# Expert stage: the prompt's gate and up matmuls in one block behind the up tiles

## The edit

The prompt's gate matmuls (m = 0) no longer follow G1 but U1, directly ahead of up's (m = 1). Up's results go to the first half of bank `H`, which otherwise holds the transposes of the sample's h. ScalarE's Silu of the prompt's gate moves from U0 to D0 in its program. Up's prompt matmuls wait until the transposes of h's first half have been read, and the transposes of the second half wait until VectorE has read the prompt's up result.

```diff
         H = st.ps("H", [P, 4, P])
+        up_p = H[:, 0:2, :]
...
-            nc.vector.tensor_tensor(h_p[:], out_p2, gs_p[:], ALU.mult).then_inc(s["h_p_made"], 1)
+            nc.vector.tensor_tensor(h_p[:], up_p, gs_p[:], ALU.mult).then_inc(s["h_p_made"], 1)
...
-                    if (p, i) == (U0, 0):
+                    if (p, i) == (D0, 0):
                         act_gate_p(act, e)
...
+            if half:
+                pe.wait_ge(s["h_p_made"], e + 1)
             for k in range(4):
                 mm = nc.tensor.transpose(H[:, k, :], h[:, k * P:(k + 1) * P], C.ident[:])
...
             if m == 1:
-                pe.wait_ge(s["gated_p"], e + 1)
+                pe.wait_ge(s["h_lo_ready"], 2 * e + 1)
...
-                        mm = nc.tensor.matmul(out_p2[j * CAP_P:(j + 1) * CAP_P, p % 2, :], (hT_p if m == 2 else xT_p)[:, k, :],
+                        mm = nc.tensor.matmul((up_p if m == 1 else out_p2)[j * CAP_P:(j + 1) * CAP_P, p % 2, :], (hT_p if m == 2 else xT_p)[:, k, :],
...
-                if p % 2 and not (last and p == D1):
-                    pe_prompt(pe, e, p // 2, first)
+                if p == U1:
+                    pe_prompt(pe, e, 0, first)
+                    pe_prompt(pe, e, 1, first)
+                if p == D1 and not last:
+                    pe_prompt(pe, e, 2, first)
```

## The program it belongs to

```python
def expert_choice_ffn(x, w_r, w_g, w_u, w_d):
    ...
    C = CAPACITY_FACTOR * T // N_EXPERTS        # 2*T/16
    aff = jax.nn.softmax(jnp.einsum('td,de->te', xt, w_r).astype(jnp.float32), axis=-1)
    gate, idx = lax.top_k(aff.T, C)
    xe = xt[idx]
    h = jax.nn.silu(jnp.einsum('ecd,edf->ecf', xe, w_g)) * jnp.einsum('ecd,edf->ecf', xe, w_u)
    ye = jnp.einsum('ecf,efd->ecd', h, w_d) * gate[..., None].astype(x.dtype)
    y = jnp.zeros_like(xt).at[idx.reshape(-1)].add(ye.reshape(-1, D))
```

## The kernel as it stood

| what | value |
| --- | --- |
| time, median of 3 | 2512.78 us (2512.59 to 2515.87) |
| profiled execution: time, span | 2513.66 us, 2512.1 us |
| granted TensorE clock | 0.979 |
| PE busy | 2375.7 us (95%) |
| DVE busy | 1262.3 us (50%) |
| ACT busy | 1024.1 us (41%) |
| POOL busy | 391.1 us (16%) |
| DMA | 346.38 MB, mean 138 GB/s |

### Profiler output for the unedited kernel

One profiled execution on the slowest core, in us unless ns is written; L12 is line 12 of the kernel. 1 busy time (PEld: TensorE's weight loads), 2 busy tenths in 40 slices (PEclk: granted clock), 3 DMA queues, 4 the chain that ended last, 5 costly groups with the idle time before them and its releaser, 6 DMA issues. The chain is left out here.

```text
span 2512.1 us, 55979 instructions
## 1 busy us (share of the span) xinstructions
PE 2375.7 (95%) x24063; PEld 2108.7 (84%) x24063; DVE 1262.3 (50%) x1658; ACT 1024.1 (41%) x1464; POOL 391.1 (16%) x265
## 2 busy tenths in 40 slices
PE   4999989999999999999999999974999999999996
PEld 3888778889999999999999888863888888888885
DVE  4123320003575574584572143355776776776776
ACT  4222131112333433333333211224676676676675
POOL 2231131111111111111011111003111111111111
PEclk9999999999999999999999999996999999999998
DMA  3112232111011011011011442524878878878876
GB/s 121 30 39 84 78 120 80 56 55 35 19 46 45 19 46 45 19 46 39 24 46 62 168 164 89 193 80 184 293 280 308 298 281 308 299 279 309 300 279 251
DMA packets 174647, 346.38 MB, mean 138 GB/s; under 512 B 10624, under 2 KB 102784, under 8 KB 174496
## 3 DMA queue, kind: packets, MB, share of 16 engines
q1 hardware_dynamic: 168160, 322.54, 35.9%
q0 software_dynamic: 6336, 21.63, 3.2%
HBM read 299.58 MB, written 44.56 MB: 137 GB/s over the span
## 5 line engine op out<-in xcount | busy, mean ns | idle before, releaser
L2145 DVE TENSOR_TENSOR ex_w_lo<-ex_raw,ex_w_hi 128x1024 fp32r<-128x1024 f32 x256 | 306.0, 1223 | 135.8 <-ACT ex_w_hi L2137 132.8
L2137 ACT ACTIVATE ex_w_hi<-ex_raw 128x1024 fp32r<-128x1024 f32 x256 | 266.1, 1058 | 58.6 <-PE ex_out L2403 55.8
L226 PE MATMUL hg_proj<-trunk_h_hi,hg_w_hi 128*128 128x320 f32 x864 | 275.1, 318 | 0.0
L228 PE MATMUL hg_proj<-trunk_h_hi,hg_w_lo 128*128 128x320 f32 x864 | 267.6, 310 | 3.3 <-issue 3.3
L227 PE MATMUL hg_proj<-trunk_h_lo,hg_w_hi 128*128 128x320 f32 x864 | 267.6, 310 | 1.2 <-issue 1.2
L2401 PE MATMUL ex_out<-ex_w_hi,ex_x_hi 128*128 128x512 f32 x512 | 205.4, 401 | 2.2 <-DVE ex_x_lo L2163 2.2
L2402 PE MATMUL ex_out<-ex_w_hi,ex_x_lo 128*128 128x512 f32 x512 | 200.3, 391 | 0.0
L2403 PE MATMUL ex_out<-ex_w_lo,ex_x_hi 128*128 128x512 f32 x512 | 200.0, 391 | 0.0
L226 PE MATMUL hg_proj<-trunk_h_hi,trunk_w_hi 128*128 128x320 f32 x544 | 172.5, 317 | 4.5 <-ACTq L248 4.5
L227 PE MATMUL hg_proj<-trunk_h_lo,trunk_w_hi 128*128 128x320 f32 x544 | 169.1, 311 | 0.0
L228 PE MATMUL hg_proj<-trunk_h_hi,trunk_w_lo 128*128 128x320 f32 x544 | 168.9, 310 | 0.0
(11 more groups left out here) (453 smaller groups left out, 5598.1 us busy)
## 6 DMA issues: line engine op xcount, KB each, us to landing
all_raw<-in_w_exp_gate_dram SPq DMA_DIRECT2D x32, 2048.0 KB, 11.5
ex_raw<-in_w_exp_up_dram SPq DMA_DIRECT2D x32, 2048.0 KB, 11.2
ex_raw<-in_w_exp_down_dram SPq DMA_DIRECT2D x32, 2048.0 KB, 17.4
trunk_w_raw<-in_w_in_dram SPq DMA_DIRECT2D x44, 512.0 KB, 4.1
hg_w_raw<-in_w_in_dram SPq DMA_DIRECT2D x18, 512.0 KB, 4.4
ya<-gm_ya SPq DMA_DIRECT2D x8, 640.0 KB, 3.4
m_a<-ma_m SPq DMA_DIRECT2D x8, 640.0 KB, 3.4
yb<-hg_Kt_b SPq DMA_DIRECT2D x8, 640.0 KB, 5.0
```

The lines of the kernel that those rows point to most:

```text
L226: nc.tensor.matmul(out, self.hi[s][:, k, :], x_hi[:, k, c], start=(k == 0), stop=False)
L228: mm = nc.tensor.matmul(out, self.lo[s][:, k, :], x_hi[:, k, c], start=False, stop=(k == KC - 1))
L2137: nc.scalar.activation(w_hi[u % RING][:], src, ACT.Copy).then_inc(s["w_hi_ready"], 1)
L2145: ops.tensor_tensor(w_lo[u % RING][:], src, w_hi[u % RING][:].bitcast(F32), ALU.subtract).then_inc(s["w_lo_ready"], 1)
```

## Timing with the edit

The edit cost 1.7% of the run time.

The changed kernel takes 2555.11 us (2551.96 to 2556.92, 4 runs) against 2512.69 us: ratio 1.017, 95% interval 1.0158 to 1.0183, 42.4 us slower. The forecast was 2528 us, at most 2540.

A forecast was written before the change was run, and what follows sets the result against it. TensorE, busy nearly throughout, was taken to bound the expert stage. The sum was 2512.8 - 5.9 (change-overs) + 20 (waits for h_lo) + 1 (final loads) = 2528 us, range 2512 to 2540.

The forecast's parts named there:

- The change-over between large and small matmuls saves 0.37 us per expert, 5.9 us in all: On TensorE around the prompt blocks: one change-over fewer per expert, 0.37 us times 16 experts, 5.9 us less.
- The gate's Silu and the place of the up result leave no wait behind: At the prompt's gate and up blocks: Silu leaves no wait, since the up result has its own bank.
- The late load makes ScalarE's split hold the h copy: In ScalarE's program: gate load issued 11 us later, so the h copy starts at 2102.1 instead of 2100.82.
- TensorE waits 1.3 us in each of 15 experts, 20 us: On TensorE: h_lo ends at 2103.4, wanted at about 2102.1; 1.3 us wait in each of 15 experts, 20 us.
- The last expert's late final loads cost 1 us: At the last expert: its late final loads add about 1 us.

## Review

### Why the prediction was right in kind and wrong in size

The kernel is 42.4 us slower (2555.11 against 2512.69 us) because each expert's gate weights are now loaded 11.7 us later: their last reader, the prompt's gate block, moved behind the up pieces, and the load that refills their buffers waits for it. ScalarE waits for these weights, to split them, in front of a copy that has nothing to do with them: that of the sample's transposed h (the h copy). TensorE waits for h_lo, the low part that VectorE makes from that copy, in 15 experts. With ScalarE's order alone changed, the split put behind the h copy, the kernel took 2509.61 us; the kernel before with only its gate load held back took 2554.89 us.

- *The change-over between large and small matmuls saves 0.37 us per expert, 5.9 us in all.* Right: with the split put behind the h copy, so that nothing waits, an expert takes 46.69 us, against 47.05 us before; 16 times 0.36 is 5.8 us. The forecast had no row for how much of the weight loads' 0.55 us overlaps the matmuls; that part was a good guess.
- *The gate's Silu and the place of the up result leave no wait behind.* Right: with the split put behind the h copy, TensorE was busy 650.00 of 650 us from 1800 to 2450 us, with the block and the Silu as changed and the up result in the bank that it shares with the transposes of h.
- *The late load makes ScalarE's split hold the h copy.* Right, and it is the cause, as the two runs above show.
- *TensorE waits 1.3 us in each of 15 experts, 20 us.* This is the term that failed. The wait is there, but it cost 45.2 us: from the issue of the gate load to that of the down load an expert of the changed kernel takes 23.59 us in the mean, and 20.58 us with the split put behind the h copy, 3.01 us less, times 15. Two parts:
  - The idle time itself, 32 us. The unit that waits for h_lo, D0's third, starts 10.55 us after the issue in the mean of 15, against 8.40 us where nothing waits: 2.15 us. The forecast let the first half land after 7.6 us, the fastest of the up load's transfers in the kernel before; the gate's split began 8.14 us after the issue in the mean (7.59 to 9.36). That is 0.5 us of the missing 0.85 us; the rest is 0.14 us from h_lo's end to TensorE's start, and a unit wanted 0.17 us sooner than reckoned.
  - The clock, 13 us, which the forecast left out. Behind the wait TensorE ran at half its clock for 3.4 us in 8 of the 15 experts, 1.6 us lost in each. With the wait filled by eight matmuls whose result nobody needs, the clock stayed at 1.00 and the kernel was 15.4 us faster (2539.74 us), 14 us of it behind the wait. The Trainium skill's page "TensorE: Matmul & The Clock Gate", section "HAM oscillation — how this bites in real kernels", tells of a kernel in which each group of matmuls starts at the lower clock after a wait for a DMA; this trace agrees in 8 of the 15 experts, with 0.51 behind such a wait, and not in the other 7, where the clock stayed at 1.00.
- *The last expert's late final loads cost 1 us.* The end of the kernel grew by about 3.2 us: from the prompt's h product in the last expert to the end of the span it takes 41.5 us, 38.3 us before. TensorE waits there 5.2 us for h_lo, against 2.8 us before. The late gate load has no part in it: with that load alone held back in the kernel before the stretch is 38.3 us, and with the whole change and the split put behind the h copy 41.9 us. That the final loads are what lengthens it was not tried by itself.

The sum, 45.2 - 5.8 + 3.2 = 42.6 us, stands beside 42.4 us measured. The range failed with the same term: its upper end, 2540 us, left 0.8 us more per expert. The longer idle time used that up, with 0.85 us, and the clock, another 0.86 us, had no price.

### What to carry to other kernels

When work is moved, ask what its old place released: the last reader of a buffer sets when the next load starts, and a load that is late by a little is paid by whatever stands behind its first user in an in-order program, here a copy that has nothing to do with it. The cheap cure is then to move that user behind the urgent work: here that took the changed kernel from 2555.11 to 2509.61 us. Price a new wait on TensorE as idle time plus the slower stretch that may follow it (here 32 and 13 us), and take a landing from the spread of its rows, not from the best.

### What was not expected of the hardware

In the changed kernel TensorE's waits for h_lo were followed by half clock in some experts and not in others, and their length did not decide it: a delay of 1.6 us of D0's third unit (10.01 us after the issue, in the expert whose gate load went out at 1916.81) cost another 1.6 us at the lower clock, one of 2.5 us (10.94 us, issue at 1867.58) cost nothing more. What tells them apart stays open.

The first half of the late gate load, 2 MB issued by SyncE to an idle queue, was in use 7.59 to 9.36 us after its issue in the changed kernel, in transfers of the same shape. The Trainium skill's page "DMA: Bandwidth & Descriptors", section "Anatomy of one DMA — SWDGE (gpsimd) path", fits 2.0 us plus the bytes at 436 GB/s to transfers that GpSimd issues. Carried over to this load, which the page does not claim, that would be 6.8 us by estimate; no first half came that early, and the measurement decides.
